# Moving 20 row fetches per stage across the score phase, and ending the old tile's sums four segments sooner

## The diff under test

In stages 1 to 6, by segment 24 the U rows done fall from 80 to 60 and by segment 30 from 96 to 76, so 52 instead of 32 stand in segments 31 to 39. The old tile's V rows ahead of the tail reach nine tenths by segment 24 instead of 28, and their end by segment 27 instead of 31. Stage 0 and the last two keep their own marks. The number of rows and what is done with each stay.

```diff
 SEGMENTS = 61
 TURN_SEGMENT = 39
 AHEAD = [48] + [40] * (TILES - 2) + [0]
-U_MARKS = ((0, 0), (1, PRELUDE), (24, 80), (30, 96), (TURN_SEGMENT, PICKS))
-V_SHARES = ((0, 0), (1, 0), (28, 9), (31, 10), (TURN_SEGMENT, 10))
+U_MARKS = ((0, 0), (1, PRELUDE), (24, 60), (30, 76), (TURN_SEGMENT, PICKS))
+V_SHARES = ((0, 0), (1, 0), (24, 9), (27, 10), (TURN_SEGMENT, 10))
 FIRST_U = ((0, 0), (1, 12), (24, 100), (30, 112), (TURN_SEGMENT, PICKS))
 EVEN_U = ((0, 0), (TURN_SEGMENT, PICKS))
 EVEN_V = ((0, 0), (1, 0), (TURN_SEGMENT, 10))
```

## The computation

```python
q = (hf @ w_q).reshape(t, 8, 2, 128)
scores = einsum('thpd,pkd->thpk', q, sub_keys)
s1, i1 = top_k(scores[:, :, 0], 16);  s2, i2 = top_k(scores[:, :, 1], 16)
...                                   # best 16 of the sums, per head
idx = (e1 * 128 + e2)                 # 128 experts for each token
gates = softmax(top_s)
act = gelu(einsum('td,tkd->tk', hb, u_tab[idx]))
y = einsum('tk,tkd->td', gates * act, v_tab[idx])
```

## Where the time went without the edit

| what | value |
|---|---|
| time, median of 3 runs | 3481.59 us (3473.87 to 3490.36) |
| profiled execution: its own time, its span | 3482.24 us, 3480.1 us |
| TensorE busy | 2548.7 us (73%) |
| VectorE busy | 2036.0 us (59%) |
| GpSimd busy | 1962.5 us (56%) |
| DMA over the span | 1181 MB, 339 GB/s |
| one U dot on VectorE | 1218 ns and 82 ns to read the sum, 1024 times |
| V sums on TensorE, 1024 rows fetched | 1338.9 us in all |

### One profiled run, no edit

How to read it: one execution, slowest core, us unless ns; L and a number is a source line. 1 busy time by engine, 2 the same in 40 slices (tenths; PEclk the granted TensorE clock), 3 DMA queues, 4 the chain that set the end, 5 groups by cost and what they waited for, 6 DMA issues and landing times.

```text
span 3480.1 us, 27456 instructions
## 1 busy us (share of the span) xinstructions
PE 2548.7 (73%) x9080; PEld 1048.1 (30%) x9080; DVE 2036.0 (59%) x4748; ACT 539.0 (15%) x1185; POOL 1962.5 (56%) x2094
## 2 busy tenths in 40 slices
PE   8996878578786787678875676577765677665687
PEld 7853554134222333124321322123212322101111
DVE  4438896476576556765567556765666456655300
ACT  3433642021111122011110001000000001000000
POOL 1003353666656565665656666666666565666665
PEclk9997999899997899898988888898888898877799
DMA  7417896999999899999999999999999899999998
GB/s 251 150 37 258 302 348 238 397 386 358 376 338 391 326 368 356 369 378 337 375 344 394 355 359 361 383 377 349 375 352 381 322 367 347 365 370 374 371 370 321
DMA packets 355213, 1181.05 MB, mean 339 GB/s; under 512 B 41968, under 2 KB 72304, under 8 KB 354816
## 3 DMA queue, kind: packets, MB, share of 16 engines
q0 software_dynamic: 296368, 1078.14, 81.5%
q1 hardware_dynamic: 57552, 96.97, 8.1%
q10 hardware_dynamic: 1152, 4.19, 0.3%
HBM read 1157.20 MB, written 21.42 MB: 339 GB/s over the span
## 4 chain that ended last, share of the span: by engine, by line
POOL 29%; PE 23%; issue 16%; DMA 11%; another core or an unknown queue 10%; DVE 5%; ACT 2%; SPq 0%; POOLq 0%; ACTq 0%; DVEq 0%
POOL ring L932 29%; PE y_psum L1014 7%; DMA ring<-in_peer_v_dram,picks_T 6%; PE tile_psum L1167 5%; DMA ring<-in_peer_u_dram,picks 3%; PE b_bank L968 3%; PE y_psum L968 2%; PE tile_psum L1146 2%; DVE ring L1399 2%; PE tile_psum L1110 1%; PE tile_psum L1109 1%; PE tile_psum L1091 1%; DMA ring<-in_w_units_dram 1%; DMA res<-in_w_units_dram 0%
## 5 line engine op out<-in xcount | busy, mean ns | idle before, releaser
L1399 DVE CUSTOM_DVE_ANT_0 ring<-ring,h_psum 128x1024 f32<-128x1024 f32 x1024 | 1231.8, 1218 | 742.3 <-DMA ring<-in_peer_u_dram,picks 657.5
L1014 PE MATMUL y_psum<-ring,spread 128*32 128x512 f32 x4096 | 1338.9, 667 | 421.2 <-DMA ring<-in_peer_v_dram,picks_T 323.4
L932 POOL DMA_INDIRECT ring<-in_peer_u_dram,picks x1024 | 969.5, 947 | 747.3 <-issue 278.0
L932 POOL DMA_INDIRECT ring<-in_peer_v_dram,picks_T x1024 | 969.0, 946 | 647.1 <-issue 275.4
L1014 PEld LDWEIGHTS y_psum<-ring,spread 128*32 128x32 f32 x4096 | 263.2, 116 | 1378.3 <-DMA ring<-in_peer_v_dram,picks_T 755.9
L1167 PE MATMUL tile_psum<-w_q,arena 128*128 128x512 f32 x512 | 247.9, 635 | 55.7 <-issue 34.0
L968 PE MATMUL b_bank<-ring 128*128 128x384 f32 (+1 forms) x544 | 200.7, 510 | 20.9 <-issue 19.4
L1167 PEld LDWEIGHTS tile_psum<-w_q,arena 128*128 128x128 f32 x512 | 102.3, 202 | 198.4 <-issue 171.6
L968 PEld LDWEIGHTS b_bank<-ring 128*128 128x128 f32 (+1 forms) x544 | 100.7, 193 | 118.6 <-issue 71.2
L1257 ACT COPY spread<-zero 128x8 f32<-128x8 f32 (+1 forms) x104 | 21.5, 207 | 721.5 <-remote 393.2
L1109 PE MATMUL tile_psum<-arena 128*128 128x128 f32 x320 | 77.2, 329 | 67.6 <-ACT arena L1312 34.1
(11 more groups left out here) (245 smaller groups left out, 2322.9 us busy)
## 6 DMA issues: line engine op xcount, KB each, us to landing
ring<-in_w_units_dram SPq DMA_DIRECT2D x42, 512.0 KB
ring<-in_peer_u_dram,picks POOLq DMA_INDIRECT x1024
ring<-in_peer_v_dram,picks_T POOLq DMA_INDIRECT x1024
arena<-in_w_units_dram SPq DMA_DIRECT2D x28, 512.0 KB, 3.9
ring<-in_w_q_T_dram SPq DMA_DIRECT2D x16, 512.0 KB, 3.5
res<-in_w_units_dram SPq DMA_DIRECT2D x14, 512.0 KB
arena<-tok_scr SPq DMA_DIRECT2D x7, 768.0 KB
w_q<-in_x_dram SPq DMA_DIRECT2D x8, 512.0 KB, 9.4
```

Source lines behind the costliest of these rows:

```text
L932: pool.indirect_dma_start(ring[:, j], None, tables[kind], bass.IndirectOffsetOnAxis(ap=at, axis=0)).then_inc(filled[j], 16)
L1014: last = nc.tensor.matmul(y_ps[quad * STEPS:(quad + 1) * STEPS, half], lines[:, quad, at:at + STEPS], ring[:, j, half * BANK:(half + 1) * ...
L1399: nc.vector.tensor_tensor_reduce(out=ring[:, j], in0=ring[:, j], in1=h_ps[:], scale=1.0, scalar=0.0, op0=ALU.mult, op1=ALU.add, accum_out= ...
```

## Measured

Run time went up by 0.96%.

| what | before | after |
|---|---|---|
| time, median of 10 runs each | 3481.6 us (3473.9 to 3501.2) | 3520.3 us (3494.8 to 3530.6) |
| profiled execution: its own time, its span | 3482.24 us, 3480.1 us | 3519.42 us, 3517.3 us |
| TensorE busy | 2548.7 us | 2473.3 us |
| VectorE, GpSimd busy | 2036.0, 1962.5 us | 2039.8, 1962.2 us |
| DMA over the span | 339 GB/s | 336 GB/s |

The kernel became slower: the ratio to before is 1.0096, with a 95% interval of 1.0067 to 1.0125. The forecast was 3457 us. The work done by VectorE and GpSimd is the same; what grew is waiting.

What follows compares the result with a forecast made beforehand. Row fetches were taken to bound the middle stages, so only stretches where they stop could be won: 3481.6 - 33 + 9, about 3457 us, 8 times in 10 between 3430 and 3490.

Steps and rivals of the forecast that it cites:

- the 33 us that were to be won where the scores end: Where the scores end, three quarters of the DMA hole, 44 us over six stages, was expected to go.
- the 9 us set against them: In the scans, fewer fetches and more TensorE sums expose the chain's latency: 1.5 us lost a stage.
- The fetches bound the middle stages: In the middle stages DMA engines stand near a share of 1.03; 512 KB take 1.26 us at 415 GB/s.
- the hole where the scores end: Where VectorE waits 14.65 us for scores and GpSimd 7.77 us, fetches stop: a mean of 7.3 us a stage.
- The scores start about 23 us sooner: Eighteen fewer fetches ahead by segment 30, at 1.26 us each, start the scores 23 us sooner against the U rows' end.
- three quarters of 44 us come back: Of the hole at the scores' end, 44 us over six stages, 33 us was expected to be won.
- The scans cost 1.5 us more a stage: In the scans, which already starve the DMA at times (0.80), the chain's latency shows more: 9 us in all.
- The change adds and removes no work: Across the kernel, the change was claimed to leave the amount of work as it was.
- The strongest way to end slower: Chain up to the scores, paced by its own waits, shortens only half of 23 us: 11 us lost a stage, 3506 us.

## Review

### Why the prediction was wrong

**The main cause of the measured 1.0096.** The change loses in stages 0 to 3, where GpSimd waits longer for slots of the ring, and wins nothing that can be measured in stages 4 to 6. Stages 1 to 3 together took 1175 to 1186 us in three profiles of the old order and 1198 to 1222 us in four profiles of the new one (two of these with lighter U rows beside the scores): means 1181 and 1211, so 30 us more. Stage 0 took a mean of 376 us in the old order and 384 in the new: 8 us more. Stages 4 to 6 took means of 1126 and 1123 us. The sum, 30 + 8 - 3 = 35 us, agrees with 0.0096 x 3482 = 33 us, though roughly, since the profiles come from comparisons in which the kernel before differed by up to 32 us. The timed runs bear out where it lies: with the new order in stages 4 to 6 alone the ratio was 0.9988 (0.9956 to 1.0021), and with stage 0 alone in the old order it was still 1.0106 (1.0065 to 1.0148).

Two things set the losing stages apart, and no run separates them. Their order also carries the input projection of later tiles, in pieces that stand between the row work; and their ring has 8 slots, against 12 from stage 4 on. So it is shown where the change loses, but only in part why. The granted TensorE clock does not account for it: it fell from 0.889 to 0.869 in stages 1 to 3, but with the new order in stages 4 to 6 alone it fell as much there (0.859 to 0.841) without a loss, and with the new V shares alone in stages 1 to 3 it stood at 0.897 there and the kernel still lost (1.0066).

Within stages 1 to 3 the extra waits are GpSimd's, for slots that hold V rows which TensorE has not summed. Over the fetches 80 to 132 of a stage (the scans) they rose by 7.0 us in the mean, from 21.2 to 28.2 (22.9 in the run with stage 0 in the old order), and over the eight fetches of the tail by 5.3 us, from 9.8 to 15.1, nearly all of it in stage 3. Sorted by what had held the slot, 20.8 of the 21.0 us and 27.1 of the 28.1 us that can be sorted in the scans were for slots of V rows. The tail's part has a shown cause: the input projection's pieces are placed by counting fetches, so they moved with the U rows in between the score matmuls. In stage 3 TensorE waited 17.03 us there for ScalarE's SiLU of such a piece, which had itself waited for the piece's matmuls, late like the scores beside the U fetches; with half of the scores still to do when the U rows ran out, GpSimd's wait grew from 10.92 to 27.91 us. With the pieces put back into their old segments it was 11.46 us. That alone did not bring the time back (1.0084), and each half of the change alone, in stages 1 to 3, cost 1.0077 (the U rows) and 1.0066 (the V rows). So each of the two shifts costs there by itself. Why they cost as much singly as together, and where most of their loss lies, was not settled.

Two steps of the forecast failed: the 33 us that were to be won where the scores end, and the 9 us set against them. Point by point:

- *The fetches bound the middle stages, and the hole where the scores end is what can be won.* Right as a place: in stage 5 GpSimd's wait there fell from 7.77 to 3.10 us. Wrong as a sum: priced in the same way, by stretches of 12 us against a DMA share of 1.03, the hole in stages 2, 3 and 5 went from 9.7, 9.0 and 3.1 us to 6.1, 23.9 and 1.3, a mean of 10.4 instead of 7.3, where three quarters were to go.
- *The scores start about 23 us sooner and VectorE no longer waits for them; three quarters of 44 us come back.* This is the step that failed first. In stages 4 and 5 the start came sooner, by 28 to 37 us against the start of the stage. But the forecast took the scores' duration as fixed, and it was not: from the first score matmul to the fourth copied bank (a bank is a quarter of a tile's scores) it went from 45 to 55 us to 66 to 86 us in stages 1 to 6. In stages 4 and 5 the scores ended only 1 us sooner against the last U row, and in stage 5 VectorE still waited 8.64 us for them. In stages 1 and 2 the start came 31 and 16 us sooner; in stage 3 it came 13 us later, behind the moved pieces, and 17 us sooner once these were put back. The profile before held the warning: two of the four banks of stage 4 came 13 and 22.5 us after the one ahead of them, where a bank without U rows beside it takes 7 us. Why a bank takes that long stays open.
- *The scans cost 1.5 us more a stage, 9 us in all.* Mis-sized and in the wrong place: up to 7.0 us a stage in stages 1 to 3, nothing in stages 4 to 6 (13.7 us of waits after, 13.9 to 19.3 in profiles of the old order).
- *The change adds and removes no work.* True of the rows. But the forecast put at nothing what is placed by counting them: the input projection in stages 1 to 3, and in stage 0, where the V shares count V rows that are never fetched. Stage 0 was taken as untouched, and lost about 8 us.
- *The strongest way to end slower was a chain (the next tile's work up to its scores) paced by its own waits, with fetch time lost ahead of the scores; about 3506 us.* Near in direction, and it describes stage 3, where the scores did not start sooner and the scans lost fetch time. In stages 4 to 6 they started sooner by more than was forecast, so it is not what happened there.

### What to carry to other kernels

Before moving one stream of work against another, list all that is placed by counting items of the moved stream, in every stage that reads the table, and see where it lands: on in-order engines one small piece that waits for another engine holds everything after it. A wait at the end of a phase is not won by starting the phase sooner unless the phase keeps its length beside its new neighbours; compare the same phase in the same trace with and without them first. And stages that differ in what else they carry, or in how many slots they have, can answer the same change differently (here 0.9988 in stages 4 to 6 alone, 1.0106 in stages 1 to 6): try it in one group of stages before all.

### What the runs showed of the hardware

- **TensorE's records run far ahead of its results.** In stage 4 after, the last matmul of the second score bank is recorded to end at 2144.6 us, its bank was copied at 2176.04, by an otherwise idle ScalarE, and the last matmul of the fourth bank is recorded to start at 2176.74. That is 32 matmuls, with their 32 weight loads, ahead. The Trainium skill (*TensorE: Matmul & The Clock Gate*, "Architectural detail: the array is 16× 32×32, not 1× 128×128") gives TensorE a queue of 64 instructions; the trace agrees. So the copies, and not TensorE's rows, tell when scores are there.
- **Beside U rows a score bank takes 13 to 38 us instead of 7.** So it was for the banks behind the first in stages 4 and 5 after the change, against 7 us in tile 0 with no U rows beside. Halving the bytes of the U fetches, and cutting the dots to 16 columns, each left four banks at 64 to 84 and 66 to 84 us. In the run with short dots, starts of TensorE and VectorE then stand about 0.70 us apart, in turn:

```profile
2530.27 1.01 PE L1167 MATMUL tile_psum<-w_q,arena 128*128 128x512 f32 x1 [1.80 <-issue]
2530.95 0.17 DVE L1400 CUSTOM_DVE_ANT_0 ring<-ring,h_psum 128x16 f32<-128x16 f32 x1 [1.31 <-issue]
...
2531.66 0.29 PEld L1167 LDWEIGHTS tile_psum<-w_q,arena 128*128 128x128 f32 x1 [2.51 <-issue]
...
2532.35 0.08 DVE L1400 DVE_READ_ACCUMULATOR2_ANT dots<- 128x1 f32 x1 [1.24 <-issue]
2533.06 1.01 PE L1167 MATMUL tile_psum<-w_q,arena 128*128 128x512 f32 x1 [1.78 <-issue]
```

2530.27, 2530.95, 2531.66, 2532.35, 2533.06: as if the engines took turns at something shared. What that is, and whether recording the trace has a part in it, was not tried.
- **The issue has a pace of its own, next to that of the DMA engines.** Issues that follow at once stand 1.24 us apart, against 1.26 us that 512 KB take at 415 GB/s. With half the rows in each U fetch beside the scores an issue took 0.88 us instead of 0.94, and issues that followed at once stood 1.19 us apart, so half the bytes made the fetches hardly quicker: the 51 issues from fetch 156 to 207 took 71 to 74 us in stages 4 to 6, after and with half the bytes alike. The Trainium skill (*Perfetto Trace Analysis*, "What "DMA-bound" means") names the issuing sequencer as a bound beside the DMA engines; the run with half the bytes agrees.
